# A hybrid decoder step: output projection by rows of tokens, router products inside it, first expert weights fetched during the routing

**Profiler page.** The page is one execution under the profiler, slowest core; times in us unless marked ns, Lnnn a source line. Parts: engine busy times, 40 slices in busy tenths (PEclk is TensorE's granted clock), DMA queues, the critical chain, the costliest instruction groups (busy, mean ns, idle before and its releaser), DMA issues.

```text
span 1384.3 us, 20630 instructions
## 1 busy us (share of the span) xinstructions
PE 1306.0 (94%) x8039; PEld 748.6 (54%) x8039; DVE 503.4 (36%) x1125; ACT 151.6 (11%) x305; POOL 124.6 (9%) x225
## 2 busy tenths in 40 slices
PE   6999999989999999999999989999999999999996
PEld 4777787767776554444444444444444444444442
DVE  2223799995025322222222222322222322222222
ACT  1012343003116000000000000000000000000000
POOL 0000009940000000000000000000000000000000
PEclk9999999999999999999999999999999999999998
DMA  9953142173334999999999999999999999999993
GB/s 347 316 194 111 43 160 84 60 268 122 122 125 187 370 426 426 425 424 425 424 426 427 425 425 425 424 425 426 426 425 424 425 425 425 426 426 416 426 425 121
DMA packets 68222, 458.70 MB, mean 331 GB/s; under 512 B 11835, under 2 KB 14357, under 8 KB 35534
## 3 DMA queue, kind: packets, MB, share of 16 engines
q1 hardware_dynamic: 55765, 440.54, 77.0%
q10 hardware_dynamic: 8105, 13.08, 2.8%
q0 software_dynamic: 4320, 4.65, 1.0%
HBM read 464.03 MB, written 8.18 MB: 341 GB/s over the span
## 4 chain that ended last, share of the span: by engine, by line
PE 52%; DMA 46%; issue 1%; DVE 1%; ACT 0%; SPq 0%; ACTq 0%; DVEq 0%
DMA wbuf<-in_w 45%; PE bank L704 13%; PE bank L1005 13%; PE bank L836 9%; PE bank L973 4%; PE bank L1032 3%; PE bank L677 3%; PE bank L650 3%; DMA x_sb<-in_x_prompt 1%; PE bank L922 1%; PE bank L978 0%; PE bank L944 0%; PE bank L719 0%; PE bank L759 0%; PE bank L893 0%
## 5 line engine op out<-in xcount | busy, mean ns | idle before, releaser
L1005 PE MATMUL bank<-wbuf,reg 128*64 128x256 f32 x3968 | 464.3, 384 | 45.6 <-DMA wbuf<-in_w 43.8
L1005 PEld LDWEIGHTS bank<-wbuf,reg 128*64 128x64 f32 x3968 | 273.8, 137 | 283.2 <-issue 96.3
L1091 DVE TENSOR_TENSOR x_sb<-x_sb,bank 128x512 f32<-128x512 f32 (+1 forms) x260 | 166.7, 684 | 265.6 <-PE bank L973 261.5
L1032 PE MATMUL bank<-wbuf,reg 128*64 128x512 f32 x992 | 223.6, 598 | 0.5 <-ACT reg L622 0.5
L704 PE MATMUL bank<-reg,wbuf 128*128 128x288 f32 x768 | 190.1, 406 | 0.0
L704 PEld LDWEIGHTS bank<-reg,wbuf 128*128 128x128 f32 x768 | 144.4, 190 | 38.2
L1032 PEld LDWEIGHTS bank<-wbuf,reg 128*64 128x64 f32 x992 | 66.4, 136 | 155.8 <-issue 135.6
L973 PE MATMUL bank<-reg 64*128 64x512 f32 x496 | 139.8, 642 | 1.1 <-DVE reg L1447 1.1
L836 PE MATMUL bank<-reg,wbuf 128*128 128x288 f32 x512 | 126.8, 409 | 3.8 <-issue 3.8
L1192 DVE SCALAR_TENSOR_TENSOR reg<-reg,small 128x256 f32<-128x256 f32 x348 | 122.8, 429 | 0.0
L836 PEld LDWEIGHTS bank<-reg,wbuf 128*128 128x128 f32 x512 | 97.9, 192 | 31.1 <-issue 4.1
(11 more groups left out here) (204 smaller groups left out, 537.1 us busy)
## 6 DMA issues: line engine op xcount, KB each, us to landing
wbuf<-in_w SPq DMA_DIRECT2D x186, 2048.0 KB, 24.6
wbuf<-in_w_in SPq DMA_DIRECT2D x28, 1024.0 KB, 11.8
wbuf<-in_w_out SPq DMA_DIRECT2D x16, 1024.0 KB, 10.1
x_sb<-in_x_prompt ACTq DMA_DIRECT2D x4, 1024.0 KB, 6.1
h_rows<-reg ACTq DMA_DIRECT2D x2, 1024.0 KB, 4.7
out<-x_sb SPq DMA_DIRECT2D x4, 512.0 KB, 4.2
reg<-in_cache_k ACTq DMA_DIRECT2D x1, 1024.0 KB, 14.4
x_sb<-in_cache_v ACTq DMA_DIRECT2D x1, 1024.0 KB, 12.0
```

Of the source, the lines that this page charges most:

```text
L1005: ins = pe.matmul(bank[b][BLK * half_:BLK * half_ + BLK, 0:256], xw[:, 2 * (k % 8) + k // 8, :], w[:, k, 256 * half_:256 * half_ + 256], s ...
L1032: ins = pe.matmul(bank[2 + part_][BLK * half_:BLK * half_ + BLK, :], hT[:, c % 2, c // 2, :], w[:, c, 1024 * half_ + 512 * part_:1024 * ha ...
L1091: return dve.tensor_tensor(out, a, b, ALU.add)
```

**Starting point.**

| | before |
|---|---|
| median of 3 runs | 1388.4 us |
| the profiled execution's own time | 1386.47 us |
| its span | 1384.3 us |
| granted TensorE clock, share of full | 0.994 |
| PE busy | 1306.0 us (94%) |
| DVE busy | 503.4 us (36%) |
| ACT busy | 151.6 us (11%) |
| DMA, mean over the span | 331 GB/s, 458.70 MB |
| chain that ended last | PE 52%, DMA 46% |
| 186 loads of expert weights, median from issue to landing | 24.6 us, 2048 KB each |

**Task.**

```python
n = rms_norm(x, norm1_g)
a, gt, q, k, v = split(n @ w_in)
c = silu(layer_norm(causal_depthwise_conv(a * sigmoid(gt))))
o = sink_softmax_attention(q, k, v)          # window 128, 8 heads
x = x + concatenate([c, o]) @ w_out          # w_out: 2048 x 2048
h2 = rms_norm(x, norm2_g)
g_prob = softmax(h2 @ w_rg + b_rg)           # top 1 of 4 groups
e_top  = top2(softmax((h2 @ w_re + b_re)[group]))  # top 2 of its 8 experts
for each expert e:                           # w1, w3: 2048 x 512, w2: 512 x 2048
    y[tokens of e] += gate * ((silu(h2 @ w1[e]) * (h2 @ w3[e])) @ w2[e])
y = x + y
```

**Modification.**

- The output projection has its result by rows: a tile of tokens is the stationary operand and 512 columns of w_out move. The tile of 32 samples is done for two groups of 512 columns at once, in four column quarters of the array (even and odd k apart). VectorE adds every piece to x, of the attention half as well, so that ScalarE no longer puts anything away and nothing is turned back.
- The router's transposes and products follow between the pieces of the second half; ScalarE squares every new piece and copies it in permuted order (xp). The rows that are stored and gathered are x before the second norm; the norm's factor per slot (rstd_of) is applied behind w1 and w3.
- Filler products behind the logits go from 8 to 5, and the sample rows' products move ahead of the rank.
- The list of steps has the first block of every expert first and later blocks behind. Experts 0 and 1 always have one block (STATIC = 2), so that w1 and a quarter of w3 of expert 1 are loaded into other space while the routing runs, and w1 of step 2 is loaded ahead of the rest of w3 and w2 of step 1.

```diff
+STATIC = 2
+            def rows_out(b, g, i, out, rows_):
+                w = view(wbuf[b], 0, CJ, 2 * GC)
+                t0, nt = TILES[i]
+                for k in range(CJ):
+                    if i < 2:
+                        ins = pe.matmul(bk(out, 512), mixT[:, rows_ + k, t0:t0 + nt], w[:, k, 512 * (g % 2):512 * (g % 2) + 512],
+                                        start=(k == 0), stop=(k == CJ - 1))
+                        continue
+                    for gg in range(2):
+                        q = 2 * (k % 2) + gg
+                        ins = pe.matmul(bank[out][32 * q:32 * q + 32, :], mixT[:, rows_ + k, TP:T],
+                                        w[:, k, 512 * gg:512 * gg + 512], start=(k < 2), stop=(k >= CJ - 2),
+                                        skip_group_check=True)
+                return ins
...
+                if n == 5:
                     pe.wait_ge(ln_red, 1)
                     pe.matmul(bk(6, T), ones, lsum, start=True, stop=True).then_inc(ln_ps, 1)
-                if m == 12:
+                if n == 7:
                     pe.wait_ge(ln_red, 2)
...
+            THEN = {(0, 1): ((0, 1), ()), (1, 0): ((2, 3), (0, 1)), (1, 1): ((4,), (2, 3)), (2, 0): ((5, 6), (4,)),
+                    (2, 1): ((7,), (5, 6)), (3, 0): ((8, 9), (7,))}
+            for n, (g, i) in enumerate(Y_AT):
...
+                rows_out(g // 2, g, i, 7 if i == 2 else (2, 0)[g % 2] + i, 0).then_inc(y_ps, 1)
...
+                turns, products = THEN.get((g, i), ((), ()))
+                for f in turns:
+                    columns(f)
+                for f in products:
+                    logits(f)
+            columns(10)
+            logits(8)
+            logits(9)
+            columns(11)
+            logits(10)
+            logits(11).then_inc(lT_ps, 1)
...
-            for i in range(8):
-                pe.matmul(bk(7, 512), ones, row[:, 0:512], start=True, stop=True)
+            for q in range(4):
+                pe.matmul(bank[7][32 * q:32 * q + 32, :], ident[0:TS, 0:TS], x3[0:TS, 2, 512 * q:512 * q + 512],
+                          start=True, stop=True, skip_group_check=True)
+            for i in range(5):
+                pe.matmul(bk(6, 512), ones, row[:, 0:512], start=True, stop=True)
...
+            sp.wait_ge(lT_ps, 1)
+            for i, (b, c, size) in enumerate(((0, 0, 2), (0, 2, 2), (1, 0, 1))):
+                if i == 2:
+                    sp.wait_ge(xd_ps, 2)
+                    sp.wait_ge(x1_stored, 48)
+                sp.dma_start(next_w[i], weights(b, 1, c, size)).then_inc(next_in[i], 16)
             sp.wait_ge(steps_ready, 1)
             n = step_count(sp)
-            with sp.Fori(1, NSTEP) as s:
+            with sp.If(2 < n):
+                e = sp.value_load(steps_i[0:1, 2:3], min_val=0, max_val=NE - 1)
+                sp.wait_ge(w_free[0][1], 1)
+                sp.dma_start(view(wbuf[0], 0, 2 * CK * GC), weights(0, e, 0, 2)).then_inc(w_in_sem[0][0], 16)
+                sp.wait_ge(h1_ps, 1)
+                sp.dma_start(view(wbuf[0], 2 * CK * GC, 2 * CK * GC), weights(0, e, 2, 2)).then_inc(w_in_sem[0][2], 16)
+            freed(1, 1)(1)
+            sp.dma_start(view(wbuf[1], CK * GC, CK * GC), weights(1, 1, 1, 1)).then_inc(w_in_sem[1][0], 16)
+            freed(1, 1)(3)
+            sp.dma_start(view(wbuf[1], 2 * CK * GC, 2 * CK * GC), weights(1, 1, 2, 2)).then_inc(w_in_sem[1][2], 16)
+            expert(2, 1, freed(2, 1))
+            with sp.If(2 < n):
+                e = sp.value_load(steps_i[0:1, 2:3], min_val=0, max_val=NE - 1)
+                for b in (1, 2):
+                    expert(b, e, freed(b, 2))
+            with sp.Fori(3, NSTEP) as s:
                 with sp.If(s < n):
                     e = sp.value_load(steps_i[0:1, bass.ds(s, 1)], min_val=0, max_val=NE - 1)
...
-            link(dve.tensor_scalar(nblk[:, 0:1], nblk[:, 0:1], 1.0, None, ALU.max))
+            link(dve.tensor_scalar(nblk[:, 0, 0:STATIC], nblk[:, 0, 0:STATIC], 1.0, None, ALU.max))
...
-                mul(hg, h1s, bk(1, 256)).then_inc(hg_ready, 1)
+                dve.scalar_tensor_tensor(hg, bk(1, 256), rstd_of[:, bass.ds(s, 1)], h1s, ALU.mult, ALU.mult
+                                         ).then_inc(hg_ready, 1)
```

More of the change, by code:

```diff
@@ L132, in hybrid_layer @@
         qg, kg = small[:, 24:25], small[:, 25:26]
-        g1, g2 = gains[:, 0:KT], gains[:, KT:2 * KT]
+        g1, g2, g2k = (gains[:, KT * i:KT * i + KT] for i in range(3))
         o = 0
@@ L173, in hybrid_layer @@
         PT = view(x_sb, 5120, 2, 512)
[L175 to L181, removed]
-        lT = view(reg, o, T)
-        xd = reg[:, o:o + 1024]
+        x1T = view(reg, 0, KT, T)
+        next_w = [view(reg, 0, 2 * CK * GC), view(reg, 2 * CK * GC, 2 * CK * GC)]
+        o = 4 * CK * GC
+        sq_junk = view(reg, o, 512)
+        xd = reg[:, o:o + 1024]
+        o += 1024
+        xw = view(reg, o, KT, BLK)
+        lT = view(reg, o, T)
+        o += 1024
+        g2w = reg[:, o:o + KT]
+        o = 2 * KT * T + (NH + NKV) * T + CJ * (PAST + TP) + CJ * NB * (PAST + TB) - 3 * D
+        assert 5 * CK * GC + KT <= o
+        xp = view(reg, o, 3, D)
+        ystage = reg[:, o:o + 1024]
         o += 1024
@@ L330, in expert @@
                     free(c + 1)
[L331 to L337, removed]
@@ L338, in expert, with freed, free @@
-                    sp.dma_start(dst, src).then_inc(w_in_sem[b][c], 16)
-            for b, done, count in ((2, yh_ps, KT), (0, y_ps, 12), (1, y_ps, KT)):
+                    dst = view(wbuf[b], c * CK * GC, 2 * CK * GC) if b < 2 else view(wbuf[b], c * CK * GC, 2, D)
+                    sp.dma_start(dst, weights(b, e, c, 2)).then_inc(w_in_sem[b][c], 16)
+            def freed(b, count):
+                def free(c):
+                    sp.wait_ge(w_free[b][c] if c < NCH - 1 else (h1_ps, h3_ps, ye_ps)[b], count)
+                return free
@@ L341, in _ @@
+            for b, done, count in ((2, half_ps, 10), (0, y_ps, Y_AT.index((1, 1)) + 1), (1, y_ps, 10)):
                 sp.wait_ge(done, count)
                 expert(b, 0, lambda c: None)
+            sp.wait_ge(lT_ps, 1)
[4 more added lines that the diff above has]
+                sp.dma_start(next_w[i], weights(b, 1, c, size)).then_inc(next_in[i], 16)
@@ L346, in _ @@
+            with sp.Fori(3, NSTEP) as s:
                 with sp.If(s < n):
                     e = sp.value_load(steps_i[0:1, bass.ds(s, 1)], min_val=0, max_val=NE - 1)
-                    for b in range(3):
-                        expert(b, e, lambda c: sp.wait_ge(w_free[b][c] if c < NCH - 1 else (h1_ps, h3_ps, ye_ps)[b], s))
+                    expert(0, e, lambda c: sp.wait_ge(w_free[0][c], s - 1) if c < NCH - 1 else sp.wait_ge(h1_ps, s))
+                    for b in (1, 2):
+                        expert(b, e, freed(b, s))
@@ L573, in _ @@
                                ).then_inc(mix_ready, 1)
[L575 to L586, removed]
@@ L593, in _ @@
+            for n in range(11):
+                squares(n)
+                permuted(n)
+                for f in {3: (1,), 4: (3,), 8: (5,), 9: (7,), 10: (9,)}.get(n, ()):
+                    columns(f)
+            columns(10)
+            squares(11)
             act.wait_ge(h2_sum, 1)
             act.activation(misc[:, 10:13], misc[:, 7:10], ACT.Sqrt, bias=eps, scale=1.0 / D).then_inc(h2_rt, 1)
-            act.wait_ge(h2_rec, 1)
-            act.wait_ge(outs, OUTS_MIX)
-            act.wait_ge(x1_part, 12)
+            permuted(11)
@@ L828, in _ @@
                     values(n - 16)
-            def half_product(b, landed, m, out, rows_, first):
-                for c in range(NCH):
-                    pe.wait_ge(w_in_sem[b][c], landed)
+            def rows_out(b, g, i, out, rows_):
                 w = view(wbuf[b], 0, CJ, 2 * GC)
+                t0, nt = TILES[i]
                 for k in range(CJ):
-                    ins = pe.matmul(bk(out, T), w[:, k, P * (m % 8):P * (m % 8) + P], mixT[:, rows_ + k, :],
-                                    start=(first and k == 0), stop=(k == CJ - 1), skip_group_check=True)
+                    if i < 2:
[7 more added lines that the diff above has]
+                                        skip_group_check=True)
@@ L849, in _ @@
                     pe.wait_ge(u_ready, 4 + CJ)
-                    for j in range(CJ):
-                        turn(bank[4 + j // 4][0:PAST, P * (j % 4):P * (j % 4) + P], up[:, j, TP:TP + PAST])
-                        ins = turn(bank[6 + j // 4][0:TS, P * (j % 4):P * (j % 4) + P], us[:, j, NB * PAST:])
+                    for i, (n_, src) in ((0, (PAST, [up[:, j, TP:TP + PAST] for j in range(CJ)])),
+                                         (1, (TS, [us[:, j, NB * PAST:] for j in range(CJ)]))):
+                        for j in range(CJ):
+                            ins = turn(bank[4 + 2 * i + j // 4][0:n_, P * (j % 4):P * (j % 4) + P], src[j])
@@ L861, in _ @@
             pe.wait_ge(ln_rt, 1)
```

(124 more changed lines are left out.)

310 lines of the change are left out of this document (152 added, 158 removed).

**Effect.** Change in run time: -0.62%.

The changed kernel took 1379.94 us (median of five, 1375.34 to 1380.63) against 1386.79 us for the kernel before (five, 1384.89 to 1391.83). The ratio is 0.9938, with a 95% interval of 0.9921 to 0.9956, so 6.1 to 11.0 us were gained. The profiled execution is the fastest of the five, 1375.34 us with a mean granted clock of 0.995; three of the others had 0.990 or 0.991 and took 1379.9 to 1380.6 us.

The account below looks back on a forecast made before the run. The expert phase was taken as bound by its weight stream, so an earlier start or fewer bytes would count: 6.4 + 1.3 = 7.7 us, 1388.4 - 7.7 = 1380.7 us, range 1373 to 1388 us.

Parts of the forecast that it names:

- the first term: Ahead of expert step 0: logits 4 us earlier, fewer fillers and moved sample rows some 2.4 us, so 6.4 us earlier.
- the second: Early loads: 5.2 MB, 12.3 us of stream, leave from behind the routing; DMA idles about 11 us, so 1.3 us remain.
- The stream bounds the phase: Expert phase: 31 steps of 12.6 MB each, about 29.6 us per step at 422 GB/s, against PE's 27.9 us.
- the exchange: First half: PE's 3.8 us wait may become one of like size behind the second layer-norm reduction.
- Order of the early loads: With w1 of step 2 also fetched ahead, buffers are full some 31 us into the phase; next frees about 42.
- The ways in which it could have ended slower: Expert 1 without tokens adds a 29.6 us step, giving 1410 us; pieces only in pairs give 1393; slower 0.09.
- Running in pairs: In the projection: four-abreast pieces that run only in pairs would cost 12 us, giving 1393 us.

**Why the prediction was right, and which of its terms were off.**

The prediction was 1380.7 us, 7.7 us under the kernel before; measured were 6.9 us between the medians and 6.1 to 11.0 us by the ratio. The main cause is that the expert phase, a stream of weights that keeps the DMA engines full to the end, begins earlier: in executions at full clock its first step starts 7.2 to 7.5 us earlier, since the router's transposes and products run between pieces of the projection and fewer fillers stand ahead of the rank. With this part of the change alone, without any early load, the kernel took 0.9965 of the time before, 4.9 us less (2.9 to 6.8). The loads made during the routing add a smaller part, 1.3 to 3.7 us by the different ways to read it. The sum and the mechanisms were right. That the sum came so close is in part luck: the first term, 6.4 us, holds in full only at full clock, and in the second, 1.3 us, what had landed and what was idled away were both put too high.

- *The stream bounds the phase.* It was said that only an earlier start or fewer bytes behind it count. Right: from 500 to 530 us the DMA engines moved 422 GB/s before and 426 GB/s after with a share of 1.01, and PE's period while it still had weights in hand was 27.91 us in both.
- *The start, 6.4 us earlier.* In executions at full clock up to there it was 7.2 to 7.5 us: step 0 began at 448.23 us before, at 441.02 us after, and at 440.76 us without the early loads. The logits came 5.5 us earlier, where 4 was the estimate. But in two traces of usual executions, one of them with w1 of step 2 loaded in its turn, step 0 starts at 445.5 and 446.4 us, 1.8 to 2.8 us ahead, as TensorE runs at its lower level of 1.2 GHz in two stretches ahead of it. The first follows PE's 3.2 us wait for the second layer-norm sum. With four filler products in that wait the granted clock was 1.00 from 320 to 350 us and the kernel took 1375.13 us, against 1379.42 us beside it; with the same four and two more in the routing it took 1378.05 us. So the half clock behind the wait seems to cost 1.4 to 4.3 us by these two, and 0.8 and 2.4 us in the traces in which the clock fell there. The prediction took the wait as an exchange for one of 3.8 us before, and left out what the clock does behind either. The kernel before paid there too (a granted clock of 0.64 from 299 to 303 us), so the exchange itself holds. The half clock in the routing, which the trace before does not have, is what the term missed; what makes it is open. The Trainium skill, TensorE: Matmul & The Clock Gate, section Part 1: The HAM clock gate (the "warmup" mystery), says that how busy PE has been sets its clock, and that the observation runs on its own time, so that the same kernel meets it differently from run to run. By that rule the clock falls behind a wait and not in every execution; the traces agree for the layer-norm wait, with a granted clock of 0.94 from 320 to 350 us in one execution, 1.00 in another with the same wait, and 1.00 once the wait was filled. For the routing they do not show it: there 0.83 stood in a stretch in which PE was busy throughout.
- *The early loads, 1.3 us.* By the timed runs it is 2.9 to 3.7 us from the ratios and 1.7 to 2.3 us from the medians, with intervals that overlap; by the traces, from step 0 to the last step, 1.8 to 2.8 us (889.7 us without them, 886.9 to 887.9 us with them in the four kernels whose first two steps ran at full clock). The mechanism was right: most of what the early loads gain is idled away, since the next buffer, the first half of w3, comes free only in step 1. Counting the preload in full would have put the kernel without it 5 us over the kernel before; it took 6.1 us less in the medians. The working was off in two places that cancel. All 12.3 us were counted as gained, but when the stream began in the kernel without early loads, at 446.1 us, the changed kernel had moved only 3.6 MB or 8.4 us of stream more, as its last early load, a quarter of w3, waited for the store of x's rows. And the buffers were full some 40 us into the phase, not 31, so that the DMA engines idled 5.2 us there in the changed kernel's fastest execution, not 11; with a gap of 1.45 us while that quarter waited, and a little more, 7.0 us were lost up to 500 us. That leaves 1.4 us in this pair of traces, as much as was predicted, from other numbers. In the changed kernel's usual execution the idle time between 480 and 495 us was 8.0 us, nearer to the 11.
- *Order of the early loads.* The prediction counted w1 of step 2, fetched ahead, as part of what fills the buffers too soon. With these loads put back in turn the time stayed (1379.46 us) and the idle time only moved from 480 to 455 us.
- *The ways in which it could have ended slower* did not come: there are 31 steps, so no step was added, and the sample pieces took 3.57 us, so they ran four abreast. Running in pairs would have doubled the four of them, which by this measure is 14 us and not 12.
- *What is open.* Without the early loads the last step is 2.4 us nearer to step 0 than in the kernel before (889.7 against 892.1 us), with the same loads in the same order. In the usual execution of the changed kernel the last step leads by 7.9 us, and that is 2.75 us of earlier start, 2.8 us by the early loads and these 2.4 us, so it is no small part. About half of it lies in two stretches in which the stream of the kernel before was slower: 414 against 418 GB/s in its first 50 us, and 420 against 426 GB/s from 1253 to 1303 us. No run isolates it, and it rests on single profiles. Nor does a run separate the projection by rows from the smaller number of fillers and the moved sample rows; they stand together in the 4.9 us. And it is not settled how the starts of usual executions of the kernel before vary, as one trace of it was taken.

A later start is not made up: with eight more fillers, 7 us of PE's time, step 1 began 11.9 us later and the last step 12.1 us later in one trace with half clock, and the timed runs were 4.6 us slower in the medians.

**What to carry to other kernels.**

Before a load is moved ahead into idle DMA time, ask when the next buffer comes free: with every buffer full, the stream waits for the slower reader, and 12.3 us of preloaded weights were worth 1.3 to 3.7. Time saved on TensorE ahead of a stream is worth its full amount only while the clock stays up: step 0 began 7.2 us earlier in one execution of the same kernel and 2.75 us earlier in another. A wait of some 3 us can cost more than its length, as half clock may follow it; filling it with four products took 4.3 us off here, and 1.4 us in a kernel that had two more fillers elsewhere. Take a trace of a usual execution, not only of the fastest, before the gain is divided among causes.

**What the hardware showed that was not expected.**

- The fastest of five executions (1375.34 us) had a mean granted clock of 0.995, the three slowest 0.990 to 0.991 at 1379.9 to 1380.6 us. The traces of executions at 1378.6 and 1379.7 us (the latter of the kernel that loads w1 of step 2 in its turn) have two stretches of half clock ahead of the stream, that of 1375.34 us has one, inside step 0. So in a kernel whose stream is bound by DMA a few microseconds of half clock ahead of it go into the time. The mean clock alone does not tell the time: in the kernel with both of PE's waits filled 0.995 stood beside 1374.9 us and beside 1379.1 us.
- Gathering the rows of step 1 took 10.5 to 11.7 us beside the weight stream, and in five of the traces (without early loads, with 13 fillers in place of 5, the changed kernel taken again, and the two with filler products in PE's waits) it stands on the chain ahead of step 1: in the kernel without early loads the gather landed at 467.48 us and step 1 began at 469.57 us, 28.8 us behind step 0, against 26.5 us before.
